# Expert weights in pairs of places: gate and up of an expert as one transfer of 16 KB a partition

## The chip, the core and the metric

The kernel runs on one core of a Trainium2 chip. TensorE does the matrix products, VectorE (DVE), ScalarE (ACT) and GpSimd (POOL) the element-wise work, and 16 DMA engines move data between HBM and the 128 partitions of SBUF. SyncE (SP) does no arithmetic: its instruction stream waits for buffers to come free and issues transfers, one after another, in program order. The metric is the device time of one execution in microseconds. Before the change the median of three runs is 1736.3 us (1735.03 to 1740.53).

## The reference

Two blocks of a model are applied to 256 tokens of width 1024, all in float32. The first block has two layers, and each of them ends in a mixture of experts: 64 experts, of which each token uses six, and a shared expert.

```python
def moe_ffn(h, router_w, router_b, w_gate, w_up, w_down, sh_gate, sh_up, sh_down):
    ...
    scores = jax.nn.sigmoid((xf @ router_w).astype(F32))
    ...
    _, topi = lax.top_k(jnp.where(emask, sel_scores, -jnp.inf), TOP_K)
    ...
    routed = routed_experts(xf, topi, topw, w_gate, w_up, w_down)
    shared = (jax.nn.silu(xf @ sh_gate) * (xf @ sh_up)) @ sh_down

    # inside routed_experts, for the rows of one expert e:
        hb = jax.nn.silu(xb @ w_gate[e]) * (xb @ w_up[e])
        yb = (hb @ w_down[e]).astype(F32) * rw[:, None]
```

An expert has gate and up weights of 1024 x 256 each and down weights of 256 x 1024: 3 MB. All 64 of a layer are read, 192 MB. The second block (attention, long convolutions, a Fourier mixer) has no experts. It takes a second input, the context (`ctx`), which the kernel begins to normalise while the last experts of layer 1 are still running.

## The kernel before

**Blocks of experts.** A layer works its experts off in 22 blocks, numbered 0 to 21, in the order `S S Q P Q P Q P P`, then `Q P` six times, then `Q`. An S or P block has two experts with room for 64 rows each, a Q block four experts with room for 32. The four experts of the two S blocks are known ahead (experts 0 to 3). All others are sorted by load at run time, and SyncE reads the number of each expert's weight rows from the tile `order` (line 1660) after it has waited for it (`m_ord`, line 1654).

**What TensorE does in a block** (`moe_pe`): the gate/up product, in eight steps k over the 1024 inputs, for each k one product per expert; then gather products for the next block and scatter products for the block before it, which spread rows over tokens and back; transposes; then the down product. In the last block (21) the order differs: the scatter of block 20 stands inside the gate/up product, ahead of step k = 4, and in layer 1 the sums for the context's normalisation stand there too. At k = 4 small filler products (`warm_next`, names `ps<-cst`) stand between the experts: three in layer 0, two in layer 1.

**Weights.** They arrive in pieces of 1 MB, 8 KB a partition. An expert has three pieces: gate and up for k 0 to 3 (called part 0), gate and up for k 4 to 7 (part 4), and down (`"d"`). TensorE waits for a gate/up piece at its first use, so that it can do k 0 to 3 of a block before the second halves are there. A block's pieces are sent in the order: all parts 0, all parts 4, all downs.

**Places.** Each piece goes to one of 20 places of 8 KB a partition (`place`): buffers of the expert layer and others that the stages before it have finished with. Numbers 0 to 5, 16 and 19 lie in `wbuf`; 6, 7, 9 and 10 in `slab`; 14, 15 and 17 in `cst`; 8 is `wP`, 18 `xT`, and 11, 12 and 13 lie in `hma`. A table made before the program is emitted gives each piece a place, in the order in which the places come free. SyncE waits, ahead of each transfer, for the last user of the place (`next_slot`), and the first time also for the stage that owned the buffer (the lists in `sp_program`).

**The context.** It is loaded into place 11 (line 1645), just ahead of the weights of block 21 in layer 1. So SyncE waits there for the last user of place 11 in block 20 or earlier; the weights of block 21 skip the places 11 and 9, since 9 is where the context's squares go.

**Order of the work.** All of it is written by hand: each engine has one program, and waits stand where the helper `on` puts them. Nothing is reordered later. SyncE's transfers share one hardware queue (q1), first in, first out.

## Time and profile before

| What | Value |
|---|---|
| median of three runs | 1736.3 us (1735.03, 1736.3, 1740.53) |
| the profiled execution's own time | 1738.22 us |
| its span, first to last instruction | 1736.4 us |
| mean granted TensorE clock | 0.986 |
| PE, DVE, ACT, POOL busy | 1670.2, 759.1, 324.8, 45.7 us |
| DMA | 576.85 MB, mean 332 GB/s |
| hardware queue q1 (SyncE) | 70992 packets, 494.74 MB, 69.2% of 16 engines |
| gate/up transfers (`in_moe_gu`) | 256 of 1024 KB |
| down transfers (`in_moe_d`) | 128 of 1024 KB |

TensorE is busy for 96% of the span, but a busy engine is not one at its peak, since matrix products are pipelined and their ends are modelled. Its share also mixes stages with different limits. The slices of the page and windows over single stages tell them apart: where the DMA engines' share stands at 1 for long, data sets the pace. A wait is read from the idle time in brackets behind an instruction in a timeline, with what ended it. SyncE's own rows are the issues of transfers; a long issue means that the queue was full. In the chain that ended last, SPq is the time in which SyncE stood at a wait.

### The profile page before, as it was taken

To read this page: it belongs to the slowest core of one execution; us is meant where nothing else is said; L and a number is where in the kernel's file an instruction comes from. 1 tells how busy PE (TensorE), PEld (TensorE's weight loads), DVE (VectorE), ACT (ScalarE), POOL (GpSimd) and SP (SyncE) were. 2 spreads that over 40 slices of the span, in tenths; PEclk is the share of its full clock that TensorE was granted. 3 is DMA by queue.
4 is the path that set the end of the run, shared out by engine and by line. 5 is a ranking of instruction groups with operands and counts; after the bars stand their busy time and mean duration, and the time that the engine had idled before them with its cause. 6 is when DMAs were issued, how large, how long until landed. Compare 5 with 4: busy or idle time off the path is not lost.

```text
span 1736.4 us, 24726 instructions
## 1 busy us (share of the span) xinstructions
PE 1670.2 (96%) x9925; PEld 1029.4 (59%) x9925; DVE 759.1 (44%) x1500; ACT 324.8 (19%) x739; POOL 45.7 (3%) x86
## 2 busy tenths in 40 slices
PE   7999999999999999998999999999999999999998
PEld 3876644554443447887946445544344487778884
DVE  1658432222222115985774222222212357746864
ACT  1111400100000004543233001100000232321221
POOL 0100000000000000010000000000000000000000
PEclk9999999999999999999999999999999999999999
DMA  9978799999999998895367999999999886324421
GB/s 402 377 277 351 325 424 424 425 424 425 424 425 425 425 419 317 310 379 228 123 242 325 424 424 424 424 425 424 424 425 420 364 332 241 121 97 146 146 79 50
DMA packets 82092, 576.85 MB, mean 332 GB/s; under 512 B 9133, under 2 KB 11437, under 8 KB 12849
## 3 DMA queue, kind: packets, MB, share of 16 engines
q1 hardware_dynamic: 70992, 494.74, 69.2%
q0 software_dynamic: 10976, 80.43, 11.9%
q8 instruction: 82, 1.34, 0.3%
q14 instruction: 42, 0.34, 0.1%
HBM read 574.08 MB, written 1.06 MB: 331 GB/s over the span
## 4 chain that ended last, share of the span: by engine, by line
PE 66%; DMA 14%; SPq 12%; DVE 3%; ACT 2%; issue 2%; DVEq 0%
PE ps L340 63%; SPq L1638 10%; DMA slab<-in_moe_gu 7%; DMA wbuf<-in_moe_gu 4%; PE ps L344 2%; ACT slab L347 1%; DMA wbuf<-in_ev_in 1%; DMA cst<-in_moe_gu 1%; SPq L1660 1%; DVE hma L567 1%; DMA wbuf<-in_ada 1%; PE ps L465 0%; SPq L1652 0%; DVE gds L788 0%; DVE hma L352 0%
## 5 line engine op out<-in xcount | busy, mean ns | idle before, releaser
L340 PE MATMUL ps<-slab 128*128 128x128 f32 (+4 forms) x3672 | 569.4, 348 | 15.3 <-DMA slab<-in_moe_gu 8.4
L340 PEld LDWEIGHTS ps<-slab 128*128 128x128 f32 (+2 forms) x3672 | 356.4, 168 | 194.8 <-issue 167.6
L340 PE MATMUL ps<-hma,wbuf 128*128 128x256 f32 (+2 forms) x1584 | 349.6, 381 | 2.2 <-DVE hma L352 1.6
L340 PEld LDWEIGHTS ps<-hma,wbuf 128*128 128x128 f32 (+1 forms) x1584 | 290.2, 190 | 49.4 <-issue 9.5
L340 PE MATMUL ps<-wbuf,slab 128*32 128x512 f32 (+2 forms) x1048 | 300.7, 612 | 8.5 <-DMA wbuf<-in_moe_gu 8.5
L347 ACT ACTIVATE slab<-ps 128x256 f32<-128x256 f32 (+5 forms) x126 | 55.6, 450 | 855.2 <-PE ps L340 841.8
L340 PEld LDWEIGHTS ps<-wbuf,slab 128*32 128x32 f32 (+2 forms) x1048 | 91.5, 135 | 147.8 <-issue 130.9
L1906 DVE TENSOR_TENSOR slab<-ps,slab 128x256 f32<-128x256 f32 x44 | 18.7, 425 | 364.1 <-ACT slab L347 364.1
L567 DVE SCALAR_TENSOR_TENSOR hma<-wbuf,cs,hma 128x1024 f32<-128x1024 f32 x102 | 130.8, 1283 | 17.9 <-DMA wbuf<-in_ada 14.4
L340 PE MATMUL ps<-cst,slab 128*32 128x512 f32 (+5 forms) x532 | 129.6, 522 | 7.7 <-DMA cst<-in_moe_gu 7.7
L340 PE MATMUL ps<-hma,slab 128*32 128x512 f32 (+1 forms) x264 | 129.2, 631 | 5.8 <-DMA hma<-in_moe_gu 4.2
L1934 DVE TENSOR_TENSOR slab<-ps,rs_t 128x512 f32<-128x512 f32 x88 | 60.9, 692 | 72.4 <-PE ps L340 72.4
L340 PE MATMUL ps<-wbuf,cst 128*32 128x512 f32 (+1 forms) x424 | 89.5, 594 | 0.0
L340 PE MATMUL ps<-slab,cst 128*64 128x512 f32 (+7 forms) x282 | 87.7, 500 | 1.7 <-ACT wP L347 0.9
L340 PE MATMUL ps<-hma,cst 128*32 128x256 f32 (+3 forms) x348 | 85.7, 469 | 0.4 <-DVE hma L567 0.4
L1921 DVE COPY slab<-ps 128x512 f32<-128x512 f32 x44 | 30.4, 692 | 116.9 <-PE ps L344 116.8
L340 PEld LDWEIGHTS ps<-cst,slab 128*32 128x32 f32 (+4 forms) x532 | 41.2, 134 | 45.4 <-issue 27.8
L340 PE MATMUL ps<-wbuf,hma 128*128 128x256 f32 (+2 forms) x288 | 56.7, 340 | 4.1 <-DVE hma L352 2.1
L340 PE MATMUL ps<-cst 128*32 128x512 f32 (+7 forms) x242 | 58.6, 472 | 0.7 <-DVE slab L3437 0.7
L352 DVE TENSOR_SCALAR cst<-ps,comb 128x128 f32<-128x128 f32 x88 | 30.1, 405 | 64.0 <-PE ps L340 64.0
L340 PEld LDWEIGHTS ps<-wbuf,hma 128*128 128x128 f32 x288 | 49.7, 190 | 11.9 <-issue 3.8
L340 PEld LDWEIGHTS ps<-wbuf,cst 128*32 128x32 f32 (+1 forms) x424 | 25.7, 123 | 51.4 <-issue 50.7
(296 smaller groups left out, 1433.4 us busy)
## 6 DMA issues: line engine op xcount, KB each, us to landing
wbuf<-in_moe_gu SPq DMA_DIRECT2D x121, 1024.0 KB, 22.5
wbuf<-in_ada POOLq DMA_DIRECT2D x60, 1024.0 KB, 7.2
slab<-in_moe_gu SPq DMA_DIRECT2D x45, 1024.0 KB, 25.3
cst<-in_moe_gu SPq DMA_DIRECT2D x41, 1024.0 KB, 23.9
wbuf<-in_moe_d SPq DMA_DIRECT2D x39, 1024.0 KB, 26.7
slab<-in_moe_d SPq DMA_DIRECT2D x35, 1024.0 KB, 25.3
hma<-in_moe_gu SPq DMA_DIRECT2D x31, 1024.0 KB, 23.8
wbuf<-in_od_in SPq DMA_DIRECT2D x30, 1024.0 KB, 5.3
```

The source lines that it names most:

```text
L340: return e.matmul(o, lhsT, rhs, start=start, stop=stop, skip_group_check=skip)
L344: return e.transpose(o, i, ident[0:n, 0:n])
L347: return e.activation(o, i, fn, bias=bias, scale=scale, accum_out=acc)
L352: return e.tensor_scalar(o, a, s1, s2, op0, op1)
L567: t = e.scalar_tensor_tensor(total, w, cs[:, c, k:k + 1], total, ALU.mult, ALU.add)
L1638: e.dma_start(place(s)[:, 0:src.shape[1]], src).then_inc(*Q.arrive(f"w{s}", key))
L1660: e.value_load(order[0:1, p0 + x:p0 + x + 1], min_val=0, max_val=128 * (NE - 1))
L1906: e.tensor_tensor(m_hh[:, q % 2, :], bank("m_gu", l, q)[:, 256:512], m_sg[:, q % 2, :], ALU.mult).then_inc(*V.up("m_hh", l, q))
L1921: e.tensor_copy(m_tp[:, q % 2, :], bank("m_tt", l, q)[:, :]).then_inc(*V.up("m_ttc", l, q))
L1934: e.tensor_tensor(m_ys[:, q % 2, f * 512:f * 512 + 512], bank("m_ys", l, q, f)[:, :], g_rows[f], ALU.mult).then_inc(*V.up("m_ysc", l, q, f))
```

## The change

Gate and up of an expert (all eight k) come in one transfer of 2 MB, 16 KB a partition, from a table of weights that is laid out for it (`moe_gu`, 4096 columns). Such a piece (`"g"`) needs two places side by side: `PAIRS` makes six of them, numbered 20 to 25, out of twelve of the old places. Down pieces, the router, the shared gate and up go to the eight places that are left (8, 11, 12, 13, 16, 17, 18, 19). Pairs and single places have a table each, so a pair only passes from one gate/up piece to another.

TensorE now waits for a whole gate/up piece at k = 0 and gives it back at k = 7. SyncE sends the pieces of the two S blocks in the order gate/up of both, then down of both; in later blocks it reads all the block's row numbers first, then sends gate/up and down. In layer 1 the weights of block 21 skip the places 11 and 24, the pair that holds the old place 9.

```diff
+        PAIRS = {20: (0, 1), 21: (2, 3), 22: (4, 5), 23: (6, 7), 24: (9, 10), 25: (14, 15)}
+
         def place(s):
+            if s in PAIRS:
+                return (wbuf[:, 0:2, :], wbuf[:, 2:4, :], wbuf[:, 4:6, :], slab[:, 7:9, :], slab[:, 1:3, :],
+                        cst[:, own_at:own_at + 4096].rearrange("p (a b) -> p a b", a=2))[s - 20].rearrange("p a b -> p (a b)")
...
-        CTX_PLACES, ctx_after = (11, 9), {}
+        CTX_PLACES, ctx_after = (11, 24), {}
...
-            out_of = [slots.ids[(slots.i + i) % NS] for i in range(NS)]
-            opening = [(out_of[s[1]] if isinstance(s, tuple) else s, *x) for s, *x in opening]
+            opening = [(s, *(x or [("used", slots.held.get(y)) for y in PAIRS[s]])) for s, *x in opening]
...
+            def pieces(q, part):
+                return [("m_w", l, BLOCKS[q][0] + x, part) for x in range(BLOCKS[q][1])]
...
-                filled += [("m_w", l, p0 + x, part) for part in (0, 4, "d") for x in range(n)]
-                freed += [("m_w", l, p0 + x, part) for part in (0, 4) for x in range(n)]
+                if q == 0:
+                    filled += pieces(0, "g") + pieces(1, "g") + pieces(0, "d") + pieces(1, "d")
+                elif q > 1:
+                    filled += pieces(q, "g") + pieces(q, "d")
+                freed += pieces(q, "g")
...
-            ready, at, turn = [s for s, *_ in own] + [s for s, *_ in opening], {None: 13, "stream": 18}, iter(freed)
+            ready = [s for s, *_ in own] + [s for s, *_ in opening]
+            at, turns = {None: 13, "stream": 18}, {}
+            for wide in (False, True):
+                turns[wide] = [s for s in ready if (s in PAIRS) == wide], iter([key for key in freed if (
+                    key is not None and key[-1] == "g") == wide])
             for key in filled:
                 last = l == 1 and key[0] == "m_w" and key[2] >= BLOCKS[-1][0]
+                ready, turn = turns[key[-1] == "g"]
                 while key not in at:
                     if not ready:
                         ready.append(at[next(turn)])
...
+            def send(q, part, rows_of):
+                src = A["moe_d"][l] if part == "d" else A["moe_gu"][l]
+                for key, r in zip(pieces(q, part), rows_of):
+                    fill(key, src[r, :])
+
             fill(("m_rt", l), A["router"][l])
             fill(("m_shg", l), A["sh_gu"][l, 0])
+            known = [[bass.ds(128 * x, 128) for x in range(2 * q, 2 * q + 2)] for q in range(2)]
+            for part in ("g", "d"):
+                for q in range(2):
+                    send(q, part, known[q])
             for q, (p0, n, rows) in enumerate(BLOCKS):
                 if q == NB - 1 and l == 1:
                     e.wait_ge(*on("used", ctx_after[CTX_PLACES[0]]))
...
-                rows_of = []
-                for part in (0, 4, "d"):
-                    for x in range(n):
-                        if part == 0:
-                            v = 128 * (p0 + x) if p0 < FIXED else \
-                                e.value_load(order[0:1, p0 + x:p0 + x + 1], min_val=0, max_val=128 * (NE - 1))
-                            rows_of.append(bass.ds(0 if ev.dry else v, 128))
-                        src = A["moe_d"][l] if part == "d" else A["moe_gu"][l, part // 4]
-                        fill(("m_w", l, p0 + x, part), src[rows_of[x], :])
+                if q > 1:
+                    rows_of = []
+                    for x in range(p0, p0 + n):
+                        v = e.value_load(order[0:1, x:x + 1], min_val=0, max_val=128 * (NE - 1))
+                        rows_of.append(bass.ds(0 if ev.dry else v, 128))
+                    send(q, "g", rows_of)
+                    send(q, "d", rows_of)
...
-                        u = unit(("m_w", l, x, k0), 4, 512)
+                        key = ("m_w", l, x, "g")
+                        u = unit(key, 8, 512)
...
-                        if k == k0:
-                            e.wait_ge(*on("landed", ("m_w", l, x, k0)))
-                        t = mm(e, p[at[i], :], m_xl[q % 2][:, k, at[i]], u[:, k - k0, :], k == 0, k == 7, True)
-                        if k % 4 == 3:
-                            t.then_inc(*P.up("m_gu", l, q, k0, i))
-                            P.also("used", ("m_w", l, x, k0))
+                        if k == 0:
+                            e.wait_ge(*on("landed", key))
+                        t = mm(e, p[at[i], :], m_xl[q % 2][:, k, at[i]], u[:, k, :], k == 0, k == 7, True)
+                        if k == 7:
+                            t.then_inc(*P.up("m_gu", l, q, i))
+                            P.also("used", key)
...
-            moe_sp(e, 1, ((19, None), (15, None), (17, None), (14, None), (11, ("d_acc", 11))),
...
+            moe_sp(e, 1, ((19, None), (17, None), (11, ("d_acc", 11)), (25, None)),
...
-    out["moe_gu"] = gu.transpose(0, 3, 1, 2, 4).reshape(2, 2, 64 * 128, 2048)
+    out["moe_gu"] = gu.reshape(2, 64 * 128, 4096)
```

What moves on the engines, at three places. First SyncE in layer 0, where it has waited for the order (`m_ord`) and sends the first weights of block 2; before, one row number is read ahead of the first transfer:

```order
L1660 TENSOR_LOAD order [waits m_ord_dve]
L1660 ISA x2
L1638 ISA [waits even_pe]
L1638 DMA wbuf<-in_moe_gu 128x2048
L1660 TENSOR_LOAD order
L1660 ISA x2
L1638 ISA [waits hyena_pe]
L1638 DMA wbuf<-in_moe_gu 128x2048
```

and after:

```order
L1684 TENSOR_LOAD order [waits m_ord_dve]
L1684 ISA x2
L1684 TENSOR_LOAD order
L1684 ISA x2
L1684 TENSOR_LOAD order
L1684 ISA x2
L1684 TENSOR_LOAD order
L1684 ISA x2
L1655 ISA [waits ada_sum_dve]
L1655 DMA wbuf<-in_moe_gu 128x4096
```

All four reads now stand ahead of the first transfer, which is twice as large. Second, SyncE in layer 1 between the weights of block 20 and those of block 21 (`in_ctxT` is the context; `m_gu_pe` counts TensorE's gate/up products, `m_ys_pe` its down products). Before:

```order
L1638 DMA hma<-in_moe_d 128x2048
L1645 DMA hma<-in_ctxT 128x2048 [waits m_gu_pe]
L1660 TENSOR_LOAD order
L1660 ISA x2
L1638 ISA [waits m_ys_pe]
L1638 DMA slab<-in_moe_gu 128x2048
```

and after:

```order
L1655 DMA hma<-in_moe_d 128x2048
L1655 ISA [waits m_ys_pe]
L1655 DMA wP<-in_moe_d 128x2048
L1671 DMA hma<-in_ctxT 128x2048 [waits m_ys_pe]
L1684 TENSOR_LOAD order
L1684 ISA x2
L1684 TENSOR_LOAD order
```

The context's load waits for gate/up products before and for down products after: by the table, the last piece in place 11 is the first half of gate/up of expert 58 before, and the down piece of expert 58 after; both belong to block 20. Third, TensorE in block 21 of layer 0, around the scatter of block 20 (four products 128x512 that wait for `m_ysc_dve`); `w8`, `w25` and so on are the arrivals in those places. Before:

```order
L340 MATMUL ps4<-slab 128x512 [waits m_ysc_dve,m_xl_dve]
L340 MATMUL ps5<-slab 128x512 [waits m_ysc_dve]
L340 MATMUL ps6<-slab 128x512 [waits m_ysc_dve]
L340 MATMUL ps7<-slab 128x512 [waits m_ysc_dve]
L340 MATMUL ps1<-wP,slab 32x512 [waits w8]
L340 MATMUL ps2<-cst 128x512 [waits m_xl_dve]
L340 MATMUL ps1<-hma,slab 32x512 [waits w11]
L340 MATMUL ps2<-cst 128x512 [waits m_xl_dve]
L340 MATMUL ps1<-wbuf,slab 32x512 [waits w3]
```

and after, from the block's first product on:

```order
L340 MATMUL ps1<-cst,slab 32x512 [waits w25,m_xl_act,m_ttc_dve]
L340 MATMUL ps1<-slab 32x512 [waits w24]
L340 MATMUL ps1<-slab 32x512 [waits w23]
L340 MATMUL ps1<-wbuf,slab 32x512 [waits w20]
L340 MATMUL ps1<-cst,slab 32x512
L340 MATMUL ps1<-slab 32x512 x2
```

The waits for weights, which stood half ahead of the scatter and half behind it, all stand at k = 0 now; the scatter and the fillers stay at k = 4.

## Rows read from the trace of the kernel before

**Rows 1.** The page of the profile: what DMA moved in 40 slices; the chain.

```profile
GB/s 402 377 277 351 325 424 424 425 424 425 424 425 425 425 419 317 310 379 228 123 242 325 424 424 424 424 425 424 424 425 420 364 332 241 121 97 146 146 79 50
...
PE 66%; DMA 14%; SPq 12%; DVE 3%; ACT 2%; issue 2%; DVEq 0%
```

**Rows 2.** Windows in the expert layers: busy us, clock, DMA share, GB/s.

```profile
410.00:640.00 230.00, 216.18 (x1265) 98.39 (x1262) 49.75 (x112) 18.86 (x50) 0.00 (x0) 0.96 1.01 425
930.00:1330.00 400.00, 386.44 (x2320) 187.99 (x2317) 94.11 (x214) 38.39 (x103) 0.00 (x0) 0.98 1.01 424
```

**Rows 3.** Timeline of TensorE, layer 0: start us, length, line, operation, count [idle before].

```profile
598.87 1.04 PE L340 MATMUL ps<-hma,slab 128*32 128x512 f32 x2 [1.39 <-DMA hma<-in_moe_gu]
601.36 0.76 PE L340 MATMUL ps<-wbuf,slab 128*32 128x512 f32 x3 [1.44 <-DMA wbuf<-in_moe_gu]
...
606.61 3.77 PE L340 MATMUL ps<-slab 128*128 128x512 f32 x20
...
636.06 3.64 PE L340 MATMUL ps<-wbuf,slab 128*32 128x512 f32 x32
```

**Rows 4.** The same timeline at the end of layer 0.

```profile
639.63 3.70 PE L340 MATMUL ps<-slab 128*128 128x512 f32 x8
643.26 1.04 PE L340 MATMUL ps<-wP,slab 128*32 128x512 f32 x2
...
652.91 0.44 PE L344 MATMUL ps<-cst,slab 128*128 128x128 f32 x2
...
655.44 0.62 PE L340 MATMUL ps<-cst,slab 128*32 128x512 f32 x1
```

**Rows 5.** Window behind the wait that ends at 601.36, layer 0.

```profile
601.00:606.00 5.00, 4.64 (x25) 1.25 (x26) 0.00 (x0) 0.00 (x0) 0.00 (x0) 0.66 1.01 423
```

**Rows 6.** Waits of SyncE (total, times, longest) and its timeline, layer 0.

```profile
SPq L1660 <- DVE order L1441: 46.8, 2, 25.9
...
199.38 1.47 SPq L1638 DMA_DIRECT2D wbuf<-in_moe_gu  x2
```

**Rows 7.** Window at the start of the dynamic stream, layer 0.

```profile
200.00:205.00 5.00, 5.00 (x43) 4.49 (x43) 0.63 (x3) 1.50 (x4) 0.00 (x0) 1.00 0.87 320
```

**Rows 8.** Timeline of SyncE around the context load, layer 1.

```profile
1339.82 0.34 SPq L1645 DMA_DIRECT2D hma<-in_ctxT  x1
1340.92 0.33 SPq L1638 DMA_DIRECT2D slab<-in_moe_gu  x1
```

**Rows 9.** Timeline of TensorE behind block 2, layer 0.

```profile
247.77 1.55 PE L340 MATMUL ps<-slab 128*128 128x512 f32 x3
```

**Rows 10.** Windows: lowest 5 us of the stream, and the late constants.

```profile
240.00:245.00 5.00, 5.00 (x44) 1.33 (x44) 0.69 (x1) 0.00 (x0) 0.00 (x0) 1.00 1.01 411
1385.00:1397.00 12.00, 11.06 (x56) 8.61 (x54) 8.34 (x21) 7.41 (x18) 1.05 (x2) 1.00 1.01 429
...
cst<-in_consts POOLq DMA_DIRECT2D x1, 3008.0 KB, 15.1
```

**Rows 11.** Window at the context load, layer 1.

```profile
1340.00:1342.00 2.00, 1.50 (x6) 0.34 (x6) 0.00 (x0) 0.00 (x0) 0.00 (x0) 1.00 0.96 348
```

**Rows 12.** Timeline of TensorE at the end of layer 1.

```profile
1321.38 0.63 PE L340 MATMUL ps<-wbuf,slab 128*32 128x512 f32 x3 [1.44 <-DMA wbuf<-in_moe_gu]
...
1355.95 0.62 PE L340 MATMUL ps<-slab 128*32 128x512 f32 x1
...
1362.03 3.72 PE L340 MATMUL ps<-slab,cst 128*128 128x256 f32 x16
1365.59 3.60 PE L340 MATMUL ps<-slab 128*128 128x512 f32 x8
1369.11 1.05 PE L340 MATMUL ps<-wbuf,slab 128*32 128x512 f32 x4
...
1376.73 0.44 PE L344 MATMUL ps<-cst,slab 128*128 128x128 f32 x2
```

**Rows 13.** DMA issues of the page: tile, queue, count, KB, us to landing.

```profile
wbuf<-in_od_in SPq DMA_DIRECT2D x30, 1024.0 KB, 5.3
```

More of the change, by code:

```diff
@@ L1596, in context_pe @@
                 t.then_inc(*P.up(*key, 0))
-        CTX_PLACES, ctx_after = (11, 9), {}
+        CTX_PLACES, ctx_after = (11, 24), {}
         def moe_sp(e, l, own, opening):
-            out_of = [slots.ids[(slots.i + i) % NS] for i in range(NS)]
-            opening = [(out_of[s[1]] if isinstance(s, tuple) else s, *x) for s, *x in opening]
-            rt, gate, up = ("m_rt", l), ("m_shg", l), ("m_shu", l)
-            filled, freed = [rt, gate], [rt, gate]
-            for q, (p0, n, _) in enumerate(BLOCKS):
+            opening = [(s, *(x or [("used", slots.held.get(y)) for y in PAIRS[s]])) for s, *x in opening]
+            rt, up = ("m_rt", l), ("m_shu", l)
+            shared_gate = ("m_shg", l)
+            def pieces(q, part):
+                return [("m_w", l, BLOCKS[q][0] + x, part) for x in range(BLOCKS[q][1])]
+            filled, freed = [rt, shared_gate], [rt, shared_gate]
+            for q in range(NB):
                 if q == UP_AT:
                     filled.append(up)
-                filled += [("m_w", l, p0 + x, part) for part in (0, 4, "d") for x in range(n)]
-                freed += [("m_w", l, p0 + x, part) for part in (0, 4) for x in range(n)]
+                if q == 0:
[3 more added lines that the diff above has]
+                freed += pieces(q, "g")
                 if q == 1:
@@ L1614, in moe_sp @@
                     freed += [up, None]
-                freed += [("m_w", l, p0 + x, "d") for x in range(n)]
-            ready, at, turn = [s for s, *_ in own] + [s for s, *_ in opening], {None: 13, "stream": 18}, iter(freed)
+                freed += pieces(q, "d")
+            ready = [s for s, *_ in own] + [s for s, *_ in opening]
[3 more added lines that the diff above has]
+                    key is not None and key[-1] == "g") == wide])
             for key in filled:
                 last = l == 1 and key[0] == "m_w" and key[2] >= BLOCKS[-1][0]
+                ready, turn = turns[key[-1] == "g"]
                 while key not in at:
@@ L1654, in moe_sp @@
                     e.wait_ge(*on("m_ord", l))
-                rows_of = []
-                for part in (0, 4, "d"):
-                    for x in range(n):
-                        if part == 0:
-                            v = 128 * (p0 + x) if p0 < FIXED else \
-                                e.value_load(order[0:1, p0 + x:p0 + x + 1], min_val=0, max_val=128 * (NE - 1))
-                            rows_of.append(bass.ds(0 if ev.dry else v, 128))
-                        src = A["moe_d"][l] if part == "d" else A["moe_gu"][l, part // 4]
-                        fill(("m_w", l, p0 + x, part), src[rows_of[x], :])
+                if q > 1:
[5 more added lines that the diff above has]
+                    send(q, "d", rows_of)
+            for p, both in PAIRS.items():
+                for x in both:
+                    slots.held[x] = slots.held[p]
             slots.ids, slots.i = list(range(NS)), 0
@@ L1768, in moe_pe @@
                 for k in range(8):
-                    k0 = k // 4 * 4
                     if k == 4:
@@ L2006, in over_sp @@
                 for w in range(3):
-                    src = A["moe_d"][l] if w == 2 else A["moe_gu"][l, w]
+                    src = A["moe_d"][l] if w == 2 else A["moe_gu"][l][:, 2048 * w:2048 * w + 2048]
                     e.dma_start(wbuf[:, (x % 2) * 3 + w, :], src[bass.ds(0 if ev.dry else row, 128), :]).then_inc(*Q.arrive(f"{L}o_w{x % 2}", (L, "over", x)))
```

12 lines of the change are left out of this document (5 added, 7 removed).

## The prediction

> **What bounds the kernel now.** I read the slices of the span and the chain that ended last first. The chain belongs to TensorE for 66%, but DMA has 14% and SyncE's queue 12% of it, and the slices stand at 424 or 425 GB/s through both expert layers [rows 1]. The windows inside the expert layers show the rest: DMA share 1.01 and 424 to 425 GB/s for 230 and 400 us on end [rows 2]. So 1 MB of weights costs 1.0486 / 0.4245 = 2.47 us, a block of four experts (12 MB) 29.6 us, a block of two 14.8 us, a pair of blocks 44.5 us, and the layer ends when the last weights are in and used. TensorE is close behind: in a block of four it idles 1.39 us and 1.44 us for the second gate/up halves, then works 606.61 to 636.06 without idling until the next block of four [rows 3].
>
> Three places matter for this change: how TensorE finishes a block after its last gate/up piece, the end of each layer, and the two points where SyncE is held up.
>
> **Term 1, the steady stretch: 0 us.** Before, TensorE works through k 0 to 3 while the second halves are still in flight, so that after the last piece only 3.6 us of work at full clock are left (half a block of four takes from 636.06 to 639.63) [rows 3, 4]. After the change the first pass, k = 0, already waits for all four experts, so the whole 7.1 us come after the last landing. The idle time gets longer and lies in one piece. In layer 0 the granted clock fell to the lower level (1.2 of 2.4 GHz) behind 2.8 us of idling, and its mean over the next 5 us was 0.66 [rows 5]. That costs 5 x (1 - 0.66) = 1.7 us of work, and I count it at every such wait from now on. It need not come: the same wait in layer 1 was not followed by it. The block then ends 8.8 us after its last landing, and 29.4 us later (606.61 to 636.06) TensorE is at the next block of four: 38.2 us, against 44.5 us of DMA. The bound stays DMA; the cover is 6 us, and were it gone each such pair would cost its excess. The pairs of places come free 9 us after the landing, and DMA then still has 16 us of queued weights (4 MB of down, 4 MB of gate/up, 2 MB of down are 24.7 us), so places do not stop it in this stretch.
>
> **Term 2, start of each dynamic stream: +3.4 us.** SyncE waits for the experts' order [rows 6] and sends the first weights at 199.38. DMA is busy for 0.87 of 200 to 205, so it begins some 1.3 us after the issue [rows 6, 7]. Now four row numbers are read ahead of the first send instead of one. One read with its send takes 1.10 us (1339.82 to 1340.92), less 0.33 us of issue: 0.77 us, three times, 2.3 us [rows 8]. The fixed experts' last down weights go to the place that waits for the modulation's column sums. They come just before the order, into time in which DMA stood idle. Later, experts 10 to 13 need the pairs of block 2, whose gate/up products end by 247.77, the first expert's some 0.5 us sooner [rows 9]. Counted at 2.47 us per MB from 203.0 (199.38 + 2.3 + 1.3), the 18 MB ahead of them are through at 247.5, and new data flows 1.3 us after 247.3: 1.1 us of idle DMA. Sum 3.4 us, and the same in layer 1.
>
> **Term 3, the rate: -2 us per layer.** Half of the packets of gate and up go away. No 16 KB rows are in the trace. The nearest are the late constants, 23.5 KB a partition, which make up most of 1385 to 1397: 429 GB/s against 424, though the edges of so short a window blur it [rows 10]. So the bounds for 256 MB of gate/up (632 us) are a gain of 1.2%, 7.6 us, and on the other side the lowest 5-us window of the stream, 411 GB/s, a loss of 21 us. I take 4 us in all, half the gain, as 16 KB lies between 8 and 23.5.
>
> **Term 4, end of layer 0: +12.3 us in all.** Before, the down weights of the last block are in use at 655.44, so the last gate/up piece, 4 MB ahead of them, was in by 645.5 at the latest. TensorE did not wait for it: it did k 0 to 3 from 636.06, the scatter from 639.63, and k 4 to 7, with three fillers, from 643.26 to 652.91 [rows 3, 4]. After: k = 0 stops at the fourth expert until 645.5 + 3.4 - 2 = 646.9. Everything else comes behind it: the rest of k 0 to 3, 3.4 us; the low clock, 1.7 us; scatter 3.6 us; k 4 to 7 with its three fillers 9.6 us. That is 18.3 us, so the block's gate/up ends at 665.2 instead of 652.9. The down weights are long there, so silu, transposes and the next layer all shift by 12.3 us. The first loads of the next layer wait for the end of gate/up before and after, so that they shift with it.
>
> **Term 5, end of layer 1: +28.6 us in all.** The context input takes place 11, and its load sits on SyncE ahead of the last block's weights. Before, that place's last tenant was a first gate/up half of the block before: it was through at 1339.8, SyncE sent the context at 1339.82 and weights from 1340.92 [rows 8], and DMA only dipped to 348 GB/s for 2 us [rows 11]. After the change the place's last tenant is a down piece of that block. SyncE now stands at this wait until the down products are through; queued behind it are all 12 MB of the last block. Step by step: the last landing of the block of four before, 1321.38 [rows 12], becomes 1322.8 (terms 2 and 3); plus 8.8 and 29.4 us (term 1) the awaited down products end at 1361.0. DMA has had nothing since 1322.8 + 24.7 = 1347.5. The context goes out at 1361.1, four reads make the first gate/up send 3.4 us later, data flows 1.3 us after that, 1365.8, and 8 MB take 19.7 us: 1385.5. Then 3.4 + 1.7 us as above, the context's sums 3.6 us (1362.03 to 1365.59), the scatter 3.5 (to 1369.11), k 4 to 7 with two fillers 7.6 (to 1376.73): 19.8 us, 1405.3 against 1376.7 [rows 12]. All of layer 1's own terms 2 and 3 are inside this.
>
> **Sum.** 12.3 + 28.6 = 40.9 us on the profiled execution (1738.2 us, span 1736.4). The median of the runs is 1736.3, 1.9 us below it, and the shift holds for either: 1736.3 + 40.9 = 1777.2, forecast 1777. What lies behind the layers waits for TensorE's results, so I let nothing absorb it.
>
> **Rivals.**
> (a) *The context load does not hold SyncE.* Then layer 1 ends like layer 0, +12.3 each: 1761 us. For it: the old wait cost next to nothing [rows 11]. Against: the order of SyncE names the down products as what it waits for, and in the old timing those end where the last block's first product starts, 1355.95 [rows 12], 16 us after 1339.82.
> (b) *The long rows run slower.* At 411 GB/s [rows 10] the gate/up stream takes 21 us more, and term 3's 4 us are not gained: 1777 + 25 = 1802 us. Against: rows of 23.5 KB did not. The Trainium skill, in DMA: Bandwidth & Descriptors, section Latency and other measured facts, warns of row pitches at large powers of two, from 512 KiB up; the pitch here goes from 8 to 16 KiB, and no row of this trace shows such a pitch.
> (c) *The other side: each transfer carries a fixed price that the stream does not hide, and half of the gate/up transfers save it.* A lone 1 MB load lands 5.3 us after its issue [rows 13], 2.8 us more than its bytes need. 128 transfers fewer would have to save (40.9 + 4) / 128 = 0.35 us each to come out level; at 0.4 us the time would be 1736.3 + 44.9 - 51.2 = 1730 us. Against: DMA share is 1.01 and the rate does not sag between transfers [rows 2]. The Trainium skill states this rule in DMA: Bandwidth & Descriptors, section Anatomy of one DMA: about 2 us fixed for each transfer; worked out from that figure, an estimate of 256 us for 128 of them if all were exposed. The windows speak against that in this stretch.
> (d) *The change does not do what it says:* the 16 KB rows are cut into 8 KB packets again. Then only term 3 falls, 1781 us; the packet count of the changed kernel tells.
>
> **How the numbers follow.** Forecast 70%, with a range of its own from 1764 (clock stays at 1.0, full rate gain) to 1790 (waits at the low clock last longer, no gain); (a) 10%; (b) 8%; (c) 5%; (d) 5%, inside the forecast's range; 2% for a time within 0.3% (5 us), which is about what a measurement here can tell from none. The range 1757 to 1795 leaves out (c), most of (b), and the 2%. Faster 0.05, same 0.02, slower 0.93.
>
> **What would show it.** Layer 0: TensorE idles once, 4 to 8 us, at the first pass of a block of four, and the last block's gate/up ends 8 to 16 us later than at 652.9. Layer 1: DMA near zero for 13 to 16 us ahead of the context's load, SyncE's wait there ending with the down products, and the last gate/up products 25 to 33 us late. The middle of the expert layers at 424 to 429 GB/s. Some 18,400 packets fewer on SyncE's queue if the rows stay whole (128 transfers of 128 rows and 16 completions). If DMA runs through in layer 1, term 5 is wrong; if the middle shows gaps of DMA, term 1 is.

## The result, and the profile after

The changed kernel takes 1781.9 us (median; 1780.8 to 1782.7), against 1736.5 us for the kernel before on the same chip: 1.0259 times as long, 95% interval 1.0245 to 1.0273. The profiled execution has a span of 1780.1 us, 43.7 more than before. From the page, first the GB/s of the 40 slices, then SyncE's queue (packets, MB, share), then the shares of the chain that ended last:

```profile
GB/s 402 378 281 338 320 412 428 427 427 427 428 427 428 428 300 321 308 389 161 127 242 412 413 426 429 427 428 428 427 428 231 284 331 267 128 94 120 165 78 49
...
q1 hardware_dynamic: 52560, 494.74, 67.2%
...
PE 61%; DMA 30%; DVE 3%; ACT 2%; SPq 2%; issue 1%; DVEq 0%
```

The same bytes travel in 18,432 packets fewer, so the rows of 16 KB stay whole. The slices inside the layers rise from 424 or 425 to 427 or 428 GB/s [rows 1]. The loss sits at two edges: the slice of 300, where layer 0 ends, and that of 231, where layer 1 ends (419 and 420 before, in slices that lie earlier: over the same stretches of time the kernel before moved 369 and 398). The chain's shares would mislead here: SPq falls from 12% to 2%, because the long chain now follows DMA landings into TensorE, though the new wait of SyncE costs 18.6 us, as the first experiment shows.

The end of layer 0, in TensorE's timeline (start us, length, line, operation, count, idle before it and what ended that):

```profile
601.34 0.62 PE L340 MATMUL ps<-wbuf,slab 128*32 128x512 f32 x1 [3.83 <-DMA wbuf<-in_moe_gu]
...
646.07 0.90 PE L340 MATMUL ps<-wbuf,slab 128*32 128x512 f32 x1 [3.82 <-DMA wbuf<-in_moe_gu]
...
651.31 3.70 PE L340 MATMUL ps<-slab 128*128 128x512 f32 x8
654.94 1.05 PE L340 MATMUL ps<-cst,slab 128*32 128x512 f32 x2
...
664.59 0.44 PE L344 MATMUL ps<-cst,slab 128*128 128x128 f32 x2
```

The block of four ahead of the end gets its last weights at the same time as before (601.34, 601.36 in [rows 3]). In the last block TensorE stands at the fourth expert until 646.07, and then everything comes in a row: k 0 to 3 (5.2 us), scatter, k 4 to 7 with three fillers. Gate/up ends at 664.59 instead of 652.91 [rows 4], 11.7 us later.

The end of layer 1, first SyncE's timeline at the context, then four windows (busy time of each engine, granted clock, DMA share, GB/s):

```profile
1372.70 0.34 SPq L1671 DMA_DIRECT2D hma<-in_ctxT  x1
1375.42 0.33 SPq L1655 DMA_DIRECT2D cst<-in_moe_gu  x1
```

```profile
1357.00:1373.00 16.00, 15.67 (x82) 7.95 (x78) 3.75 (x9) 1.89 (x5) 0.00 (x0) 1.00 0.00 0
1373.00:1377.00 4.00, 0.00 (x0) 0.00 (x0) 0.51 (x2) 0.00 (x0) 0.00 (x0) 0.97 0.98 307
1377.00:1393.00 16.00, 3.80 (x4) 0.36 (x4) 0.00 (x0) 3.47 (x5) 0.00 (x0) 0.50 0.97 412
1398.00:1405.00 7.00, 6.56 (x27) 1.60 (x28) 0.00 (x0) 0.00 (x0) 0.00 (x0) 0.57 1.01 425
```

SyncE sends the context at 1372.70 (1339.82 before [rows 8]) and the first weights of the last block 2.7 us later. DMA carries nothing for 16 us, then starts slowly. TensorE's rows begin with the last landing of the block of four ahead and the end of its gate/up; then it waits for four pieces one after the other:

```profile
1333.24 1.06 PE L340 MATMUL ps<-wbuf,slab 128*32 128x512 f32 x1 [3.83 <-DMA wbuf<-in_moe_gu]
...
1343.15 3.77 PE L340 MATMUL ps<-slab 128*128 128x512 f32 x20
...
1383.25 1.89 PE L340 MATMUL ps<-cst,slab 128*32 128x512 f32 x2 [10.57 <-DMA cst<-in_moe_gu]
1387.96 1.91 PE L340 MATMUL ps<-slab 128*32 128x512 f32 x2 [2.83 <-DMA slab<-in_moe_gu]
1393.55 1.92 PE L340 MATMUL ps<-wbuf,slab 128*32 128x512 f32 x2 [3.68 <-DMA wbuf<-in_moe_gu]
1398.44 1.06 PE L340 MATMUL ps<-wbuf,slab 128*32 128x512 f32 x1 [2.97 <-DMA wbuf<-in_moe_gu]
...
1404.75 3.72 PE L340 MATMUL ps<-slab,cst 128*128 128x256 f32 x16
...
1419.45 0.44 PE L344 MATMUL ps<-cst,slab 128*128 128x128 f32 x2
```

Gate/up of layer 1 ends at 1419.45 instead of 1376.73 [rows 12]: 42.7 us, of which layer 0 brought 11.7, so layer 1 adds 31.0.

### The profile page after: what moved, and what is told of

It reads as the page before. It is cut to its first block, busy times and chain, and to the rows that moved or that the text cites. A ratio compares the mean times of both kernels' runs of the same rounds, so it can differ in the third digit from the quotient of the medians.

```text
span 1780.1 us, 24384 instructions
## 1 busy us (share of the span) xinstructions
PE 1676.6 (94%) x9925; PEld 1027.6 (58%) x9925; DVE 758.7 (43%) x1500; ACT 324.8 (18%) x739; POOL 45.7 (3%) x86
## 4 chain that ended last, share of the span: by engine, by line
PE 61%; DMA 30%; DVE 3%; ACT 2%; SPq 2%; issue 1%; DVEq 0%
PE ps L340 59%; DMA wbuf<-in_moe_gu 28%; PE ps L344 2%; ACT slab L347 1%; DMA wbuf<-in_ev_in 1%; SPq L1655 1%; DVE hma L572 1%; SPq L1684 1%; PE ps L470 0%; DMA wbuf<-in_ada 0%; DVE gds L793 0%; DVE hma L352 0%; ACT hma L347 0%; SPq L638 0%; ACT xT L347 0%
## 5 line engine op out<-in xcount | busy, mean ns | idle before, releaser
L340 PE MATMUL ps<-slab 128*128 128x128 f32 (+5 forms) x3720 | 617.5, 358 | 11.0 <-issue 4.3
L340 PEld LDWEIGHTS ps<-slab 128*128 128x128 f32 (+3 forms) x3720 | 364.7, 167 | 173.6 <-issue 153.6
L340 PE MATMUL ps<-wbuf,slab 128*32 128x512 f32 (+2 forms) x832 | 369.5, 628 | 49.5 <-DMA wbuf<-in_moe_gu 48.6
L340 PEld LDWEIGHTS ps<-wbuf,slab 128*32 128x32 f32 (+2 forms) x832 | 106.3, 140 | 233.9 <-issue 165.9
L340 PE MATMUL ps<-cst,slab 128*32 128x512 f32 (+6 forms) x532 | 202.7, 529 | 10.6 <-DMA cst<-in_moe_gu 10.6
L340 PE MATMUL ps<-wbuf,cst 128*64 128x512 f32 (+1 forms) x640 | 143.4, 595 | 0.3 <-DMA wbuf<-in_moe_gu 0.3
L572 DVE SCALAR_TENSOR_TENSOR hma<-wbuf,cs,hma 128x1024 f32<-128x1024 f32 x102 | 130.8, 1282 | 18.3 <-DMA wbuf<-in_ada 14.6
L340 PE MATMUL ps<-slab,cst 128*32 128x512 f32 (+7 forms) x282 | 100.2, 499 | 3.3 <-DMA slab<-in_moe_gu 2.1
L340 PEld LDWEIGHTS ps<-wbuf,cst 128*64 128x64 f32 (+1 forms) x640 | 41.9, 129 | 90.1 <-issue 88.8
L340 PE MATMUL ps<-cst 128*32 128x512 f32 (+7 forms) x242 | 79.5, 472 | 0.7 <-DVE slab L3464 0.7
L340 PE MATMUL ps<-wP,slab 128*64 128x512 f32 (+1 forms) x144 | 65.4, 597 | 0.0
```

The lines of the kernel that those rows point to most:

```text
L340: return e.matmul(o, lhsT, rhs, start=start, stop=stop, skip_group_check=skip)
L572: t = e.scalar_tensor_tensor(total, w, cs[:, c, k:k + 1], total, ALU.mult, ALU.add)
```

## The experiments

The theory to be tested: two separate costs, SyncE's hold at the context (layer 1) and TensorE's work behind a later last landing (both layers), while the longer rows gain a little and the start of each stream loses as much. The main rivals: one of the two is the whole of it; or the loss lies in places that come free in pairs; or transfers have a price of their own. In all diffs the kernel changed is the one after, where nothing else is said.

**The context's place alone.** Block 20's down pieces keep out of place 11:

```diff
-                    if not (last and s in CTX_PLACES):
+                    early = l == 1 and key[-1] == "d" and key[2] >= BLOCKS[-2][0]
+                    if not (last and s in CTX_PLACES or early and s == 11):
```

> The changed kernel, with one rule more in the table of places of layer 1: the down weights of the block before the last do not take place 11 either, so that the context's place has its last tenant in block 18 and SyncE is not held there. My theory (the hold at the context is one cost, the work left behind the last landing another): DMA runs through, the last gate/up landing of layer 1 comes at 1333.2 + 45.6 us of queued bytes = 1378.9 instead of 1398.4 on the changed kernel's clock, and the tail behind it (18 to 21 us) stays: 20 to 23 us less than 1781.9, about 1760, range 1757 to 1764. Rival, 'the hold is all of layer 1': 31 us less, 1751, layer 1 ends where before ended. Rival, 'the hold is not what makes layer 1 late' (the pairs come free too late): within 4 us of 1782, and DMA is empty at the same place.

Measured: 1763.3 us, 18.6 less. SyncE's issue of the context, the window that was empty, and TensorE at the last block's last landing and behind it:

```profile
1326.55 1.33 SPq L1672 DMA_DIRECT2D hma<-in_ctxT  x1
```

```profile
1357.00:1373.00 16.00, 14.39 (x74) 7.25 (x70) 4.27 (x10) 5.25 (x10) 0.00 (x0) 1.00 1.01 429
```

```profile
1378.97 1.06 PE L340 MATMUL ps<-wbuf,slab 128*32 128x512 f32 x1 [3.84 <-DMA wbuf<-in_moe_gu]
...
1399.11 0.44 PE L344 MATMUL ps<-cst,slab 128*128 128x128 f32 x2
```

DMA runs at 429 GB/s where it stood still, and the landing comes at 1378.97 (1378.9 expected). To hit it that closely took luck: the last landing of the block of four ahead came 2.3 us sooner than in the changed kernel (1330.94), and from there it took 48.0 us, not the 45.6 counted. The tail behind it stays, 20.1 us. The time is inside the expected range, towards its end; the hold is one cost, not the whole.

**The work alone.** Scatter and context sums move from k = 4 to k = 0, ahead of the fourth expert's wait; the fillers go:

```diff
-                        if q == NB - 1 and l == 1:
-                            rstd_pe(e, "ac", a_csq)
-                        if q == NB - 1:
-                            scatter_pe(e, l, q - 1, 0)
-                            scatter_pe(e, l, q - 1, 1)
...
-                        if k == 4 and i > l and q == NB - 1:
-                            warm_next(e, cst, 512, 1)
+                        if k == 0 and i == n - 1 and q == NB - 1:
+                            if l == 1:
+                                rstd_pe(e, "ac", a_csq)
+                            scatter_pe(e, l, q - 1, 0)
+                            scatter_pe(e, l, q - 1, 1)
```

> The changed kernel, with the work that stood between k = 3 and k = 4 of the last block (the scatter of the block before, in layer 1 also the context's sums) moved ahead of the wait for the fourth expert's gate/up weights, and the fillers there left out. My theory (a third to a half of each layer's loss is TensorE's own work behind the last landing, at a low clock): layer 0's last gate/up ends 7 to 9 us behind the landing at 646.1 instead of 18.5, layer 1's 10 to 13 us behind 1398.4 instead of 21.0: 18 to 22 us less, about 1762, range 1758 to 1767. Rival, 'the late landings are the whole of it': under 5 us less, 1777 or more. In layer 1 DMA stays empty as before it.

Measured: 1759.6 us, 22.3 less. In layer 0 gate/up ends 7.0 us behind the landing instead of 18.5; the last row is its end in layer 1:

```profile
645.56 0.62 PE L340 MATMUL ps<-wbuf,slab 128*32 128x512 f32 x1 [0.25 <-DMA wbuf<-in_moe_gu]
...
652.55 0.44 PE L344 MATMUL ps<-cst,slab 128*128 128x128 f32 x2
...
1398.56 0.44 PE L344 MATMUL ps<-cst,slab 128*128 128x128 f32 x2
```

In layer 1 the last weights, sent at 1364.5, land 21.6 us later, at 1386.1, and gate/up ends 12.5 us behind that (10 to 13 expected). TensorE's work behind the landing is the other cost.

**Both together.**

> Both edits: place 11 kept from the block before the last, and the last block's scatter, context sums ahead of the fourth expert's wait, fillers left out. My theory (the two costs are separate and add up to the whole loss): layer 0 ends at 646.1 + 7.1 = 653.2 (652.9 in the kernel before), layer 1 at 1378.9 - 11.4 + 7 to 10 = 1375 to 1378 (1376.7 before): 1734 to 1741, the same as before within 0.3%. Rival, 'a third cost is in the steady stretch or at the openings (reads, idle waits of 4 us, low clock)': 1745 or more. Rival, 'the longer rows gain more than 1%': 1730 or less.

Measured: 1741.7 us, 40.2 less (18.6 + 22.3 = 40.9): the two add up. Against the kernel before the ratio is 1.0029 (1.0019 to 1.0040), the time 0.7 us above the expected window. Gate/up ends within 1 us of the kernel before (652.91 and 1376.73):

```profile
652.42 0.44 PE L344 MATMUL ps<-cst,slab 128*128 128x128 f32 x2
...
1377.66 0.44 PE L344 MATMUL ps<-cst,slab 128*128 128x128 f32 x2
```

No third cost of size is left.

**The hold alone, in the kernel before.**

```diff
                     e.wait_ge(*on("used", ctx_after[CTX_PLACES[0]]))
+                    e.wait_ge(*on("used", ("m_w", 1, BLOCKS[-2][0], "d")))
```

> The kernel before, with only one wait added: SyncE waits for the first down weights of the block before the last to be through (in layer 1, ahead of the context's load), as the changed kernel does. My theory (SyncE's hold empties DMA and costs by itself, but smaller pieces let TensorE work meanwhile): SyncE goes on at 1356.0 instead of 1339.8, DMA is empty for some 14 us, second gate/up halves in at 1378, downs at 1388 against a need at 1379: 7 to 11 us more than 1736.5, 1745, range 1742 to 1749. Rival, 'the hold is paid in full whatever the piece size': 16 us or more, 1752 and up. Rival, 'no cost by itself': 1736 to 1738.

Measured: 1750.5 us, 14.4 more than its reference (1736.1), between the expected range and that of the rival that the hold is paid in full. SyncE went on at 1356.83 as expected. TensorE then:

```profile
1364.52 1.88 PE L340 MATMUL ps<-slab 128*32 128x512 f32 x2 [7.76 <-DMA slab<-in_moe_gu]
...
1371.89 0.62 PE L340 MATMUL ps<-wbuf,slab 128*32 128x512 f32 x1 [0.92 <-DMA wbuf<-in_moe_gu]
1375.44 3.72 PE L340 MATMUL ps<-slab,cst 128*128 128x256 f32 x16
...
1390.15 0.44 PE L344 MATMUL ps<-cst,slab 128*128 128x128 f32 x2
```

I had let the second halves' landing decide (1378; the first halves are 9.9 us of bytes ahead of it, 1368). It does not: the first halves came at 1371.89, and behind them TensorE has 18.3 us of work without a wait. So the hold needs no pairs, and it costs 14.4 of the 17.0 us by which SyncE is late even with small pieces.

**Smaller pieces in the same places.** Each gate/up piece as two transfers of 8 KB rows, waited for at k = 0 and k = 4, first halves of a block ahead (in `send` and `moe_pe`):

```diff
...
+                        e.dma_start(place(p)[:, 0:2048], src[r, 0:2048]).then_inc(*Q.arrive(f"h{p}", (*key, 0)))
...
+                        e.dma_start(place(p)[:, 2048:4096], src[r, 2048:4096]).then_inc(*Q.arrive(f"w{p}", key))
...
+                        if k == 0 and True:
+                            e.wait_ge(*on("landed", (*key, 0)))
+                        elif k == 0 or k == 4 and True:
                             e.wait_ge(*on("landed", key))
```

> The changed kernel with its pairs of places and its order of SyncE kept, but each gate/up piece sent as two transfers of 8 KB rows, waited for apart (k = 0 and k = 4), the first halves of a block ahead of its second halves. My theory (the loss is made of the piece size at the ends and of SyncE's hold at the context; where the pieces lie costs nothing): the kernel before with the hold alone took 1750.5, so this one takes 1750 to 1755; layer 0's last gate/up ends near 652.9 as before, and SyncE's hold at the context ends near 1357, as in that run. Rival, 'places that come free in pairs delay the stream': 1762 or more, with gaps of DMA inside the layers.

Measured: 1764.2 us. The expectation missed by 9 us, and the rival seems to have it. SyncE's timeline at the start of layer 0, two windows there and one at the start of layer 1 show why:

```profile
200.17 0.94 SPq L1665 DMA_DIRECT2D wbuf<-in_moe_gu  x2
210.79 0.33 SPq L1665 DMA_DIRECT2D cst<-in_moe_gu  x1
...
211.85 1.24 SPq L1671 DMA_DIRECT2D wbuf<-in_moe_gu  x2
```

```profile
205.00:210.00 5.00, 5.00 (x26) 1.59 (x24) 0.67 (x3) 0.00 (x0) 0.00 (x0) 1.00 0.40 165
210.00:215.00 5.00, 5.00 (x44) 4.50 (x41) 2.29 (x5) 2.64 (x8) 0.00 (x0) 1.00 0.63 218
...
933.00:938.00 5.00, 5.00 (x31) 2.40 (x28) 0.42 (x1) 0.92 (x3) 0.00 (x0) 1.00 0.05 13
```

Two first halves go out, then SyncE waits 10 us for the third expert's pair, and the second halves of the first two, whose places it already holds, stand behind that wait. My order of the halves made this gap. It is worth (426 - 165 + 357 - 218) x 5 / 427 = 4.7 us of bytes against the changed kernel. Layer 1 has the same gap, and the ends of gate/up tell what both cost: layer 0 ends 5.7 us behind the kernel before (658.57 against 652.91), layer 1 11.7 us behind the kernel before with the hold (1401.85 against 1390.15), which is the miss. So this run doesn't clear the pairs of blame by itself; the one with both moves, which keeps them and ends where the kernel before ends, does.

**Row length alone.** Two transfers of 8 KB rows on one semaphore, waited for together:

```diff
-                e.dma_start(place(s)[:, 0:src.shape[1]], src).then_inc(*Q.arrive(f"w{s}", key))
+                w = 2048 if key[-1] == "g" else src.shape[1]
+                for c in range(0, src.shape[1], w):
+                    e.dma_start(place(s)[:, c:c + w], src[:, c:c + w]).then_inc(*Q.arrive(f"w{s}", key))
```

> The changed kernel, with each gate/up piece sent as two transfers of 8 KB rows on one semaphore, so that TensorE still waits for both: only row length and number of transfers go back. My theory (the longer rows give 0.7%: 427 to 428 GB/s instead of 424 to 425): the dense 440 us of each layer take 3 us longer, 1782 + 6 = 1788, range 1784 to 1791, packets on SyncE's queue back at 70,992. Rival, 'each transfer has a fixed price that the stream shows': 128 more transfers at 0.35 us or more, 1827 and up. Rival, 'the row length does nothing': 1780 to 1783 and 427 to 428 GB/s as in the changed kernel.

Measured: 1787.6 us, 5.7 more; 70,992 packets. The window of layer 0 that has 427 GB/s with long rows:

```profile
410.00:640.00 230.00, 211.61 (x1256) 100.00 (x1255) 48.03 (x107) 20.36 (x54) 0.00 (x0) 0.96 1.01 424
```

Long rows give 0.7%, 2.9 us a layer on average. The 128 transfers more cost 0.045 us each at the most.

**The reads.** Each row number read just ahead of its own gate/up transfer:

```diff
-                    send(q, "g", rows_of)
+                        fill(("m_w", l, x, "g"), A["moe_gu"][l][rows_of[-1], :])
```

> The changed kernel, with each row number read just ahead of its own gate/up transfer again, instead of all of a block's ahead of the first. My theory (SyncE stands still with an empty queue at the start of each dynamic stream and behind the hold at the context, so the three extra reads are paid there, some 1.7 to 2 us each): first dynamic transfer of layer 0 at 199.4 instead of 201.1, 3 to 5 us less in all, 1778, range 1775 to 1780. Rival, 'the reads are hidden by what DMA still has': 1781 to 1783.

Measured: 1780.3 us, 1.6 less, at the edge of both, with runs that spread over 3.2 us. The first dynamic transfer came at 199.58 instead of 201.12, but the third, which waits for a pair, at 211.86 instead of 211.74, and the window 210 to 215 fell from 357 to 216 GB/s. What is sent sooner is waited for later: the last landing of the block of four ahead of the end comes 0.8 us later than in the changed kernel in layer 0 and 0.3 sooner in layer 1 (601.34 and 1333.24 there):

```profile
602.12 1.01 PE L340 MATMUL ps<-wbuf,slab 128*32 128x512 f32 x1 [3.82 <-DMA wbuf<-in_moe_gu]
...
1332.95 1.06 PE L340 MATMUL ps<-wbuf,slab 128*32 128x512 f32 x1 [3.85 <-DMA wbuf<-in_moe_gu]
```

Behind the context, too, the first weights go out 1.6 us sooner (1.10 us after it, not 2.72), and the last of them land only 0.1 us sooner (25.6 us after it, not 25.7). So the reads are hidden. That this run's profile is 2.2 us shorter comes mostly from the clock: behind the wait in layer 1 it was 0.69 over 1333 to 1338 instead of 0.50, and that gate/up product took 1.4 us less.

**The fillers.** Into the waits, each ahead of an expert's:

```diff
-                        if k == 4 and i > l and q == NB - 1:
+                        if k == 0 and i > l and q == NB - 1:
```

> The changed kernel, with the fillers of the last block (three in layer 0, two in layer 1) moved from k = 4 to k = 0, one ahead of an expert's wait each, into the time in which TensorE waits for weights; scatter and context sums stay at k = 4. My theory (work behind the last landing is paid in full, and the low clock behind the wait comes from the idling): layer 0's landing stays at 646.1, fillers no longer behind it (3.2 us) and k 0 to 3 at the full clock again (3.7 instead of 5.2 us): gate/up ends at 660.0 instead of 664.6; in layer 1 2.1 us of fillers, and the clock stays low, since the waits there add up to over 20 us: 6 to 8 us less than 1781.9, 1775, range 1773 to 1778. Rival, 'the clock does not follow from this idling': 5.3 us less, k 0 to 3 in 5.2 us as before. Rival, 'fillers were hidden': 1781 or more.

Measured: 1768.5 us, 13.5 less, twice what I expected. The last landing in layer 0 and the last two in layer 1, with what follows, and a window behind the latter:

```profile
645.41 0.62 PE L340 MATMUL ps<-wbuf,slab 128*32 128x512 f32 x1
...
656.16 0.44 PE L344 MATMUL ps<-cst,slab 128*128 128x128 f32 x2
...
1386.32 1.91 PE L340 MATMUL ps<-wbuf,slab 128*32 128x512 f32 x2 [1.70 <-DMA wbuf<-in_moe_gu]
...
1391.21 0.62 PE L340 MATMUL ps<-wbuf,slab 128*32 128x512 f32 x1 [1.35 <-DMA wbuf<-in_moe_gu]
...
1405.42 0.44 PE L344 MATMUL ps<-cst,slab 128*128 128x128 f32 x2
```

```profile
1391.00:1396.00 5.00, 4.79 (x32) 2.00 (x33) 0.00 (x0) 0.00 (x0) 0.00 (x0) 1.00 1.01 428
```

Layer 0 ends 8.4 us sooner: 0.7 by a sooner landing, 1.7 by the clock in k 0 to 3, and 6.1 in k 4 to 7 (9.7 us in the changed kernel, 3.6 now). I had counted 3.2 for the fillers. They also take the experts' products apart, and these are fast only side by side: in the changed kernel's rows at k = 4 one expert's two passes take 1.05 us, while all four experts together need 0.9 us a step (3.6 for four). In layer 1 k 4 to 7 give back 4.1 us for the same reason, and there I expected the low clock to stay. It came back to 1.00 with two fillers between the waits, and k 0 to 3 took 3.6 us instead of 6.3. So the low clock behind the waits was 1.7 and 2.7 us of the loss.

**Towards a faster version.** Four kernels. First halves in the last three blocks only, with the context's place, the reads, and no fillers; scatter and context sums stay at k = 4:

```diff
...
+                    if part == "g" and q >= NB - 3:
...
```

> The changed kernel with 16 KB rows up to block 18, the last three blocks of a layer in halves (8 KB rows, waited for apart, first halves ahead), place 11 kept from the block before the last, row numbers read one by one, and the last block's fillers left out. My theory (piece size is bad only where TensorE's work stands behind the last landing, and the longer rows and the reads are worth some 3 us per layer): from the run with the context's place and the work moved, 1741.7: the four-block ahead of the end ends 3.5 to 5 us sooner per layer, the reads give 1.7 us per layer, 1729, range 1724 to 1734, against 1736.1 for the kernel before. Rival, 'what is left is bound by DMA's bytes alone': 1736 or more.

Measured: 1741.2 us, 1.0018 (1.0008 to 1.0029): the rival. Layer 0's gate/up ended at 649.30 as planned, but then TensorE waits for down weights, and the first transposes behind the layer start where they did (663.63, 663.58 in the kernel before):

```profile
649.30 0.44 PE L344 MATMUL ps<-cst,slab 128*128 128x128 f32 x2
...
653.05 1.04 PE L340 MATMUL ps<-xT,slab 128*32 128x512 f32 x2 [0.43 <-DMA xT<-in_moe_d]
655.49 0.63 PE L340 MATMUL ps<-hma,slab 128*32 128x512 f32 x3 [1.39 <-DMA hma<-in_moe_d]
```

Then both moves and the reads, the context's sums ahead of the second expert's wait:

```diff
...
+                        if k == 0 and i == 1 and q == NB - 1 and l == 1:
+                            rstd_pe(e, "ac", a_csq)
```

> The run with the context's place and the work moved (1741.7), with two edits more: row numbers read one by one, and the context's sums put into the earlier wait for the second expert's weights, so that only the scatter stands ahead of the fourth's. Theory A (TensorE's work is what ends layer 1): the 2.7 us of waiting there go, the reads give 1.6 us: 4 us less, 1738, range 1735 to 1740. Theory B (the bytes of the last down weights end each layer whatever TensorE does, as in the run with halves in the last three blocks, where TensorE waited for down weights): gate/up ends sooner, but TensorE then waits for the down weights, and at most the 1.6 us of the reads are gained: 1740 to 1742.

Measured: 1739.8 us, 1.0014 (1.0005 to 1.0023): 1.9 less than 1741.7, where the two theories meet and too little to tell them apart: the intervals overlap, and in the profiles gate/up of layer 1 ends later than with both moves alone (1379.27 against 1377.66).

The same with another order of transfers at the start of the dynamic stream:

```diff
...
+                if q == 2:
+                    return g[0:2] + d[0:2] + g[2:] + d[2:]
+                if q == 4:
+                    return d[0:1] + g + d[1:]
```

> The refined run (1739.8) with another order of SyncE's transfers at the start of each layer's dynamic stream: in block 2 the first two experts' down weights go ahead of the third and fourth expert's gate/up weights, in block 4 one down piece ahead of the gate/up weights, so that DMA has something to carry while SyncE waits for pairs of places. Theory A (each dip of DMA at the start shifts the whole stream): the dip at 210 to 215 (213 GB/s) goes, that at 245 to 255 shrinks by one piece, 2 to 4 us per layer: 1733 to 1736, level with the kernel before or a little under it. Theory B (pairs come free by TensorE's pace, and what is carried earlier only makes DMA wait longer at the next pair): the idle time moves from 210 to 245 and the time stays at 1739 to 1741.

Measured: 1734.8 us, 0.9990 (0.9982 to 0.9999): 5.0 less, as theory A had it. The window 210 to 215, first of the refined kernel, then of this one:

```profile
210.00:215.00 5.00, 5.00 (x40) 3.68 (x37) 1.59 (x4) 1.47 (x5) 0.00 (x0) 1.00 0.68 213
```

```profile
210.00:215.00 5.00, 5.00 (x41) 3.96 (x38) 1.71 (x5) 1.85 (x6) 0.00 (x0) 1.00 0.97 410
...
245.00:250.00 5.00, 5.00 (x37) 2.02 (x30) 1.09 (x3) 0.38 (x1) 0.00 (x0) 1.00 0.95 333
```

The first dip is gone, the second stays (329 before it). The weights of the block of four ahead of layer 0's end are in at 598.39, 3.0 us sooner than in the kernel before: about what the long rows give in a layer.

And that one with fillers in a wait of block 19:

```diff
+                        if k == 0 and i > 0 and q == NB - 3:
+                            warm_next(e, cst, 512, 1)
```

> The same as the run with early downs, and three fillers of 512 columns in the waits of the last block of four but one (block 19), one ahead of each expert's wait, so that TensorE does not idle 3.8 us there. Theory A (the low clock behind that wait lies on the path, since TensorE works without a wait from there to the end of the layer): k = 1 to 7 of that block take 7.1 us instead of 8.5 to 9.9, 1 to 2 us less per layer, 2 to 4 us less than the run beside it. Theory B (the last down weights' bytes end the layer anyway): the same time as the run beside it within 1 us.

Measured: 1734.2 us, 0.9989 (0.9980 to 0.9998): theory B. Block 19 of layer 0 took 7.1 us instead of 8.6 behind its wait, but gate/up ended at 650.26 against 650.44: the next landing decides. The last two kernels beat both the changed one and the one before, the latter by 0.1%, which is hardly more than the measurement can tell.

## Why the prediction was right, and where its terms missed

The forecast was 1777 us (1757 to 1795), slower; measured 1781.9. The sum was 40.9 us. The profiles differ by 43.7, the medians by 45.4, since the profiled execution of before lay 1.7 above its median in the later count (1738.2 and 1736.5), and that of after did not. That remark of the sum, "the shift holds for either", was off by this much.

- **Term 1 (0 us): right in its bound, and in its sizes in layer 0.** One wait of 3.8 us ahead of a block of four, just under the 4 to 8 us foretold, gate/up 8.7 us behind the landing (8.8), and no loss of rate in the middle. In layer 1 the clock stayed low for longer (0.50 over 1333 to 1338, against 0.66 over 601 to 606), and the same took 9.9 us (1333.24 to 1343.15).
- **Terms 2 and 3 (3.4 and -2): the sizes missed.** Together +1.4 was forecast; the last landing of the block of four moved by 0.0 us in layer 0 and, less layer 0's 11.7, by 0.2 in layer 1 (1333.24). Term 3 is -2.9 on average by the run with 8 KB rows, so by difference term 2 is some 3 us: near the forecast 3.4, but by luck. The step that failed is that the reads are paid in full (2.3): reading one by one brought neither layer's landing forward by more than 0.3 us, since the transfer behind them waits for a pair anyway. In their place stand dips that the term had only at 247: (426 - 357) x 5 / 427 = 0.8 us at 210 to 215, which it left out, and 1.1 us at 245 to 250 (423 to 333), which it had. The rest of the 3 us is not traced.
- **Term 4 (12.3): measured 11.7**, with the landing at 646.07 (646.9) and 18.5 us behind it (18.3).
- **Term 5 (28.6): right in mechanism, 2.4 us short.** Less layer 0's 11.7, the context went out at 1361.0 (1361.1 forecast). That is luck in part: the landing that the step starts from came 1.3 us sooner than forecast (1321.5, not 1322.8), and the block behind it took 1.3 us more (39.5, not 38.2), at the low clock of term 1. The first weights went out at 1363.7 (1364.5). From there to the last landing I counted 1.3 us until data flows and 19.7 of bytes; it took 23.0. The windows show the rest: of the 1.23 MB up to 1377 the context is 1.05, 6.59 MB follow up to 1393, so that of the 8.39 MB 1.62 are left, 3.8 us at 425 GB/s: the last byte at 1396.8 (an estimate from these windows), the landing 1.6 us behind it. The step left out that stretch behind the last byte, though the 2.8 us over the bytes stood in [rows 13]. And the low clock, 1.7 us by [rows 5] from one short wait, cost 2.7 behind four long ones.
- **Rivals.** (a) fell with the empty 16 us; the run without the hold shows what it would have been, 1763 (1761 forecast). (b) fell with 427 GB/s. (c) fell twice: the time, and 0.045 us for a transfer. (d) fell with the packets.

What stays open: the last 1.0 us of the 43.7, which lies behind layer 1, the part of term 2 that is not traced, and whether the refined kernel gained anything.

## What to carry to other kernels

A transfer made larger costs nothing while the queue is deep, and what it moves behind the last landing where a stage ends: look at the last block, and put work that needs no weights ahead of the wait. A change of places must be read to the one tenant that a later load waits for: what stands at that wait is everything behind it in the queue. A gain in rate is worth only as much as the start of the stream leaves of it, so look there for gaps before changing the middle.

## What the runs showed of the hardware

- With gate/up in rows of 16 KB (down weights, a third of the bytes, keep 8 KB) the stream ran at 427 to 428 GB/s, with all rows of 8 KB at 424 to 425, on the same queue and into the same places.
- On a queue that had run empty, with only the context's 1 MB sent 2.7 us ahead, 8 MB took 23.0 us from issue to last landing, 3.4 us over the bytes at 427 GB/s (19.6), 1.6 of them behind the last byte (an estimate from the windows). The Trainium skill, DMA: Bandwidth & Descriptors, section Anatomy of one DMA, puts about 2 us fixed on a transfer of GpSimd's path, most of it between the last byte and the semaphore. These transfers are SyncE's; the kind of cost agrees where the queue had run empty, and the size is the trace's. The 2 us that rival (c) cites are this figure, of GpSimd's path too. In the run with 8 KB rows 128 more transfers cost 0.045 us each at the most: there a full queue hides it.
- Products of 32 columns of four experts, issued in turn, take 0.9 us a step, those of one expert alone 1.05 us. A filler between them is therefore dearer than itself: 2 us, not 1.1.
- In layer 1 of the changed kernel TensorE's clock was 0.57 behind waits of 10.57, 2.83, 3.68 and 2.97 us. With fillers in the last two waits, which left 1.70 and 1.35 us of idling there, it was 1.00.
